# Expert layers of a decoder trunk: a ring of six gathered rows instead of eight

### Which function is being tuned?

```python
def peer(h, w_q, sub_keys, u_tab, v_tab):
    xf = h.reshape(-1, D_MODEL)                              # D_MODEL = 1024
    q = (xf @ w_q).reshape(n, H_P, 2, D_HALF)                # H_P = 8, D_HALF = 128
    s = jnp.einsum('nhcd,hckd->nhck', q, sub_keys)
    s_top, i_top = lax.top_k(s, TOPK)                        # TOPK = 16
    cand = (s_top[:, :, 0, :, None] + s_top[:, :, 1, None, :]).reshape(n, H_P, TOPK * TOPK)
    c_top, c_idx = lax.top_k(cand, TOPK)
    ...
    ids = i1 * N_KEYS + i2
    gates = jax.nn.softmax(c_top, axis=-1)
    ...
        act = jax.nn.gelu(jnp.einsum('td,thkd->thk', xb, u_tab[ib]), approximate=False) * gb
        return jnp.einsum('thk,thkd->td', act, v_tab[ib])
```

### What was edited?

The number of row buffers goes from 8 to 6. With it the wait of each gather becomes one for the slot six back instead of eight back, and the buffer and arrival semaphore of a slot are chosen modulo 6. Nothing else is changed: `rows`, `rows_in`, `gather`, `dot` and `experts` take the number from this constant.

```diff
--- before.py
+++ after.py
@@ -744,7 +744,7 @@
                 last.then_inc(y_ps, 1)
 
 
-RING = 8
+RING = 6
 GROUP = 2
 GROUPS = TOPK // GROUP
 NEG = -3.0e38
```

### What does the profiler show before the change?

The page is one execution under the profiler, slowest core; times in us unless marked ns, Lnnn a source line. Parts: engine busy times, 40 slices in busy tenths (PEclk is TensorE's granted clock), DMA queues, the critical chain, the costliest instruction groups (busy, mean ns, idle before and its releaser), DMA issues. The chain is left out here.

```text
span 3787.3 us, 33626 instructions
## 1 busy us (share of the span) xinstructions
PE 3075.0 (81%) x11016; PEld 1590.8 (42%) x11016; DVE 2232.6 (59%) x5195; ACT 1216.9 (32%) x3520; POOL 1235.5 (33%) x1099
## 2 busy tenths in 40 slices
PE   7956788888888888886889888688888888887886
PEld 6542333433434433332566566433343334443332
DVE  2883367676667766763233333367666666766664
ACT  1130134333433433332223122133433443433333
POOL 0000144444444344443000101044444444444543
PEclk9976899999999999999999888899999999999999
DMA  3010499999999999998100154499999999999998
GB/s 148 0 63 11 183 421 421 410 421 420 407 410 421 410 416 421 420 418 345 56 2 2 69 205 158 179 421 421 410 420 418 405 418 421 419 416 420 417 417 336
DMA packets 182763, 1192.73 MB, mean 315 GB/s; under 512 B 22991, under 2 KB 32895, under 8 KB 44981
## 3 DMA queue, kind: packets, MB, share of 16 engines
q0 software_dynamic: 154368, 1128.34, 72.1%
q1 hardware_dynamic: 25229, 60.56, 4.3%
q10 hardware_dynamic: 2992, 1.70, 0.2%
HBM read 1186.53 MB, written 4.46 MB: 314 GB/s over the span
## 5 line engine op out<-in xcount | busy, mean ns | idle before, releaser
L1268 PE MATMUL p_acc<-p_rows,p_diag 128*128 128x512 f32 (+1 forms) x4160 | 1916.7, 606 | 457.9 <-ACT p_diag L958 456.4
L1108 DVE CUSTOM_DVE_ANT_0 p_rows<-p_rows,p_x_n 128x1024 f32<-128x1024 f32 x1024 | 1244.3, 1224 | 791.6 <-DMA p_rows<-in_peer_uv,p_ids 790.0
L876 POOL DMA_INDIRECT p_rows<-in_peer_uv,p_ids x1024 | 1174.8, 1147 | 1441.9 <-PE p_acc L1268 1306.7
L1268 PEld LDWEIGHTS p_acc<-p_rows,p_diag 128*128 128x128 f32 (+1 forms) x4160 | 753.3, 190 | 1497.0 <-issue 782.9
L950 ACT ACTIVATE p_acts<-p_dots 128x2 f32<-128x2 f32 x520 | 105.2, 202 | 888.2 <-DVE p_dots L1108 887.5
L958 ACT ACTIVATE p_diag<-ident,p_gated 128x128 f32<-128x128 f32 x1024 | 355.2, 394 | 16.7
L1217 PE MATMUL p_q_bank<-p_w_q,p_xT 128*128 128x256 f32 x1024 | 239.2, 388 | 22.2 <-issue 18.7
L953 ACT ACTIVATE p_gated<-p_acts,p_gates 128x1 f32<-128x1 f32 x1024 | 245.6, 287 | 16.7
L1217 PEld LDWEIGHTS p_q_bank<-p_w_q,p_xT 128*128 128x128 f32 x1024 | 199.1, 195 | 77.1 <-issue 50.3
L924 ACT COPY p_q_rows<-p_q_bank 128x256 f32<-128x256 f32 x68 | 25.2, 371 | 429.2 <-PE p_q_bank L1217 429.2
L1778 POOL MEMSET d_one<- 1x1 f32 x1 | 0.1, 88 | 380.3 <-POOLq L60 380.3
(11 more groups left out here) (359 smaller groups left out, 2755.5 us busy)
## 6 DMA issues: line engine op xcount, KB each, us to landing
p_rows<-in_peer_uv,p_ids POOLq DMA_INDIRECT x1024
p_w_q<-in_peer_w_q SPq DMA_DIRECT2D x16, 768.0 KB
a_arena<-in_ab_w_in SPq DMA_DIRECT2D x16, 512.0 KB, 8.7
a_arena<-in_ab_w_out SPq DMA_DIRECT2D x1, 4096.0 KB, 12.9
p_w_q<-in_peer_w_q SPq DMA_DIRECT2D x32, 128.0 KB, 3.4
c_w_out<-in_c_w_out SPq DMA_DIRECT2D x1, 4096.0 KB, 28.4
d_past<-in_c_w_out SPq DMA_DIRECT2D x1, 4096.0 KB, 13.9
c_w_in<-in_c_w_in SPq DMA_DIRECT2D x1, 2688.0 KB
```

Of the source, the lines that this page charges most:

```text
L876: nc.gpsimd.indirect_dma_start(out=rows[:, slot % RING, :], out_offset=None, in_=w[f"peer_uv{layer}"], in_offset=bass.IndirectOffsetOnAxis ...
L1108: last = nc.vector.tensor_tensor_reduce(rows[:, k % RING, 0:D_MODEL], rows[:, k % RING, 0:D_MODEL], x, 1.0, 0.0, ALU.mult, ALU.add, dots[: ...
L1268: last = nc.tensor.matmul(acc[done % 2][0:n, at], diag[:, slot // GROUP % 4, j, 0:n], rows[:, (slot + j) % RING, D_MODEL + 512 * b:D_MODEL ...
```

### How fast was the old version?

| | |
|---|---|
| median of 3 runs | 3790.56 us (3785.78 to 3793.63) |
| profiled execution | 3789.12 us, span 3787.3 us |
| TensorE (PE) busy | 3075.0 us (81%) |
| VectorE (DVE) busy | 2232.6 us (59%) |
| ScalarE (ACT) busy | 1216.9 us (32%) |
| GpSimd (POOL) busy | 1235.5 us (33%) |
| queue of the gathers | 154368 packets, 1128.34 MB |

### What happened to the run time?

Slower: a run takes 9.4% more time than it did.

The kernel with six row buffers takes 4146.2 us (4139.0 to 4155.8), against 3792.1 us with eight on the same chip: 1.0937 times as long, with an interval of 1.0922 to 1.0952. That is 354 us slower, 2.2 times the 160 us that were forecast, and outside the range.

What follows compares the result with a forecast made beforehand. The prediction took the expert layers to be bound by the gathers' DMA transfers; 62 query projections missing by 2.6 us each add 160 us to 3790 us, giving 3950 us, range 3865 to 4070 us.

Steps and rivals of the forecast that it cites:

- The query's term: Loop of a row buffer with the query projection in it: 17.6 us against 15.1 us, missing by 2.6 us, 160 us in all.
- The 11.7 us from landing to issue: Expert layers, where a head's query projection comes in between: time from a row's landing to the next gather's issue, 702.30 to 714.04.
- The forecast's short end: Case of latencies at the short end in the query's loop: about 1.9 us lost a head, 3905 us.
- The ordinary loop is 13.4 us and still fits in 15.1 us: Row buffer's loop without a query projection: 7.5 us plus about 5.9 us, within six gathers of 2.51 us.
- The time from landing to the next issue, 7.5 us: First part of the ordinary loop: dot at 727.16, gather at 734.67, the wait for the pair's second row included.
- The time from issue to landing, 5.9 us by estimate: Second part of every loop: 0.94 us of issuing, 2.5 us of transfer and 2 to 3 us of latency.
- Lost once per head: In the transfer-bound expert layers, idleness from the query's loop is lost: 2.6 us for each of 62 projections, 160 us.

### Why was the prediction wrong: the ordinary loops did not fit either?

**That the kernel gets slower, and where: right.** The change moves no work; the wait of VectorE for gathered rows grew from 790 to 1140 us, as much as the whole difference. Forecast 3950 us, measured 4146 us.

**The query's term: near in size, in part by luck.** The forecast was that the step of each head in which TensorE projects the queries (3.6 us) returns a row buffer too late, 2.6 us a head, 160 us in all. With one of the projection's eight products left, and ScalarE's first GELU moved ahead of its wait for the projection, the six-buffer kernel cost 205 us instead of 354 us: the query's part is 149 us, 2.3 us for each of 64 heads. The lateness is real: the GELU's move alone gave back 104 us. But the parts of the sum were off. The 11.7 us from landing to issue were read off one head, and are 12.9 us on average in the kernel before; 60 projections stand in the loops and not 62 (two of 32 are ahead of the loop in each layer); and the loss was not one on top of ordinary loops that fit. The forecast's short end does not follow from its terms either: with 2 us of latency they give 2.1 us a head and 3920 us, not 1.9 us and 3905 us.

**"The ordinary loop is 13.4 us and still fits in 15.1 us": the step that failed.** The forecast took 7.5 us from landing to the next issue and 5.9 us from issue to landing, and gave these loops no cost. With the query's part cut and moved out of the loop, six buffers still cost 205 us, 3.2 us a head or 0.2 us a gather. Two things were wrong in it.

- The time from landing to the next issue, 7.5 us, was read off one undisturbed row. In the kernel before, the rows of a step's second half, well behind the query's part, take 7.4 to 9.3 us on average, with the routing on VectorE, ScalarE's table loads and GpSimd's own issue (0.94 us in the median, 1.15 us on average) between them. With six buffers and without the query's part it is 8.4 us for the first and 7.8 us for the second row of a pair, 8.1 us on average.
- The time from issue to landing, 5.9 us by estimate, is that of a gather out of an empty queue; alone it measures 5.2 us. But the full rate needs more than that. Gathers alone, three in flight and evenly issued, land 2.48 us apart with 6.7 us from issue to landing. When each of them was issued 0.75 us later, 5.9 us were left for this at the full rate (three landings of 2.49 us less 1.5 us from a landing to the issue that waits for it), and they landed 2.83 us apart: 5.9 us are too few. In the loop of the kernel that is 8.1 + 6.7 = 14.8 us of the 14.9 us that six buffers have at the full rate: nothing is left for a row that is late or a pair that comes together.

**The main cause.** Six buffers leave too few gathers queued to cover rows that come back unevenly, in pairs and with delays, and the DMA engines fall below their full rate in every step: 205 of the 354 us come from this in ordinary loops, and 149 us from the query's late rows on top. In the trace a gather's first packet came about 6.6 us after its issue with eight buffers, 4.1 us with six, and 1.6 us for a gather alone. That it is the unevenness, and not the mean time of the loop alone, is shown by gathers alone in six buffers. Issued one by one, each buffer 8.2 us after its landing, they land 2.50 us apart (414 GB/s); the six-buffer kernel without the query's part returns its buffers after 8.1 us on average, and lands 2.73 us apart. Issued in pairs, the gathers alone land 2.77 us apart (378 GB/s), with no other engine at work. With eight buffers and the query cut the kernel has 2.52 us (419 GB/s). The pairs of that test are closer than the kernel's: 1.24 us between the two, where the kernel has 1.72 us in the median.

The loss shows in two forms, both on the page of the profile: of 350 us, 210 us are time in which the DMA engines had no packet, and 140 us are longer packets, of which the forecast knew none. With eight buffers the loop has 19.9 us; with 6.7 us from issue to landing 13.2 us are left, and an ordinary row needs 8 to 9 us of them and a query's row 12 to 13 us, so both fit. With seven it has 17.4 us, and the kernel takes 3886 us: most of the loops fit and the query's doesn't. TensorE's lower granted clock is a small part at most: in the six-buffer kernel without the query's part, the gathers that landed with the clock at its full level were still 2.70 us apart, against 2.72 us for all.

**"Lost once per head": too simple.** A late pair costs each time it occurs, and little of it is made up: gathers alone landed 2.48 us apart with three in flight and with five, so there is no faster rate to catch up with. One pair in eight made late by 5 us cost 3.5 us each. The query's late rows are such a case; but with the query cut, landings came 0.4 us or more too late on average at seven of the sixteen rows of a step, and these small losses added up to more.

What stays open is why the packets get longer when little is queued, and why 5.9 us are too few for the full rate, where a gather alone lands in 5.2 us. Nor was it measured apart how much of the 205 us in the kernel is the return in pairs and how much the delays by routing, table loads and GpSimd's issue, and no test has the kernel's own distance of 1.72 us within a pair; the gathers alone show that closer pairs by themselves are enough for a loss of this size.

### What carries over to other kernels?

A ring that feeds a stage bound by DMA is sized by the mean and spread of its whole loop, not by its best case: take landing to reissue as an average over the steps from the trace, add the time from issue to landing at the full rate (6.7 us here, not the 5.2 us of a lone gather), and leave room for uneven returns beyond that: here the sum came to 14.8 us of 14.9 us with six rows, and 205 us were lost. The first row given up cost 95 us and the second 259 us, so slack is measured by taking one row away at a time. Where rows can't be spared, the order in the consumer can be worth about as much as one: one GELU moved ahead of a wait gave back 104 us of the 354 us.

### What did the runs show of the hardware?

- A gather of 128 rows of 8 KB alone lands 5.2 us after its issue begins, the first packet 1.6 us after it. The Trainium skill, DMA: Bandwidth & Descriptors, section Anatomy of one DMA, gives about 2.0 us plus the bytes over 436 GB/s; for 1.05 MB this comes to 4.4 us, an estimate by that page. The measurement is 0.8 us longer, and decides.
- Two such gathers in flight land 2.90 us apart, three to five 2.48 us (420 to 423 GB/s), if they are issued evenly. Their 8 KB packets took 383 ns on average with one gather in flight, 355 ns with two and 315 ns with three.
- With six buffers and three held back, gathers issued one by one moved 414 GB/s, in pairs 1.24 us apart 378 GB/s, and one by one but 0.75 us later 368 GB/s.
- The same packets took 5% longer in all when the queue was shallow: 2871 us against 2731 us for 154368 packets.
- With most expert products halved in number TensorE was busy 308 of 520 us instead of 385 us, and its granted clock there was 0.77 instead of 0.95. A product took 860 ns on average instead of 642 ns, and so took back part of what was saved.
